# Two transformer blocks on one core: adding the attention mask in TensorE and reading shifted scores from the banks

## The chip, the cores and the metric

The kernel runs on one core of a Trainium2 chip. The metric is device time in microseconds (us), the median of several executions. Times inside the kernel come from one profiled execution and count from the start of its span.

## What is computed

The reference runs two transformer blocks over 512 tokens of width 1024. The part that matters here is the sliding-window attention of the first block: 8 query heads of width 64 in 2 groups that share keys and values, blocks of 128 queries against 256 keys (the previous block of 128 and their own), a causal window of 128, and one extra logit (the sink) per head.

```
s = einsum('bnqhgd,bnkhd->bnhgqk', qb, kw) * scale          # scale = 64 ** -0.5
valid = (kpos <= qpos) & (qpos - kpos < WINDOW) & (kpos >= 0)
s = where(valid, s, -inf)
probs = softmax(concatenate([s, sink]))[..., :-1]
o = einsum('bnhgqk,bnkhd->bnqhgd', probs, vw)
```

Beside it stand a gated delta rule, two MLP-like stages, retention, differential attention and a mixture of experts; none of them is touched.

## The kernel before

The kernel is a chain of blocks. In each, every engine has its own instruction list, semaphores order them, and no engine goes into the next block before all are through with the one at hand. The block of the attention (L717 to L910) follows the projections.

**Units.** Eight units `AU[i] = (n, g)`: block n of 128 queries, group g of four heads. `qT` holds the rotated queries, feature major, two heads to 128 partitions; `kT` holds each group's keys twice, in partitions 0 to 63 and 64 to 127, with a block of zeros in front. `windows` (in the tile `c_attn`) holds two masks of 128x256, zero or -1e30; `ident` (in the tile `cbase`) is the identity.

**TensorE** (L735 to L795). `scores(i)` makes four products of 64 rows by 256 columns, one per head: h even uses partitions 0 to 63 and bank 2(i%2), h odd partitions 64 to 127 and bank 2(i%2)+1; two units' scores have two banks each. Then per round of the loop: `scores(i + 1)`, eight 128x128 transposes of the probabilities of unit i into banks 4 and 5 (L783, after the exponential), `turn_out(i - 1)` (two transposes of the output, L765), eight products with the values (L792, after ScalarE has copied the transposes out at L900). At the front, `scores(0)` and `scores(1)` stand between two groups of four sums of squares for the delta rule's norms (L741); a single logarithm on ScalarE (L893, the last of three) needs the second group, and ScalarE comes to the first exponential (L878) behind it.

**VectorE** (L818 to L871). `shifted(i)` scales the scores and adds the mask (L829, two instructions, one per bank, from banks into `att_s`), takes each row's maximum (L834), the larger of it and the sink (L836), subtracts it (L838) and forms the sink's gap (L839); then it scales rows for the delta rule (L842, from unit 2 on). Behind it come `low(i - 2)` (L860) and `normalised(i - 1)` (L849, L851, L855).

**Semaphores.** `soft = Steps(..., "mask", "max", "sink", "shift", "gap")` counts VectorE's five steps per unit. `scores(i)` waits for "mask" of unit i - 2, when its banks have been read; ScalarE's exponential (L878) waits for "shift".

Of the kernel before, what the change touches and what calls it, by code (L numbers as in the profile page):

```python
# [17 lines left out]
ALU = mybir.AluOpType  # L18
ACT = mybir.ActivationFunctionType
AX = mybir.AxisListType.X  # L20

P = 128
# [7 lines left out]
AH, AKV, AHD = 8, 2, 64  # L30
# [97 lines left out]
def build(nc, IN, out):  # L128
    ctx = ExitStack()
    with ctx:  # L130
# [7 lines left out]
        def early(name):  # L138

            early_sems.append(early_ctx.enter_context(nc.semaphore(name)))  # L140
            return early_sems[-1]
# [13 lines left out]
        def place(name, at, shape, dtype=F32):  # L155
            n = int(np.prod(shape[1:]))
            assert at + n <= slab_floats, (name, at + n)
            names[name] = nc.alloc_sbuf_tensor_at(name, shape, dtype, offset=base + 4 * at)
            return names[name]
# [19 lines left out]
        ident, ones = cbase[:, 0:P], cbase[:, P:2 * P]  # L179
# [12 lines left out]
        ps = ctx.enter_context(nc.psum_tensor("ps", [P, 8, T], F32))  # L192
# [280 lines left out]
        with phase() as block:  # L473
            @block.sync
            def _(sp):
                sp.dma_start(cbase[:], IN["k_base"][:, 0:4 * P]).then_inc(consts_in, 16)
                for t in range(TT):
                    sp.dma_start(x_tok[:, t, :], IN["x"][0, t * P:t * P + P, :]).then_inc(x_in, 16)
                stream_in(sp, 0)
# [57 lines left out]
        qT = place("qT", o_arena, [P, TT, T])  # L537
# [11 lines left out]
        windows = c_attn[:, 2 * T + 5 * P:2 * T + 9 * P].rearrange("p (w n) -> p w n", w=2)  # L549
        o_at = o_arena + 3232 + 2176  # L550
        kT = place("kT", o_at, [P, AKV, P + T])
# [7 lines left out]
        sink_in, rope_done = early("sink_in"), early("rope_done")  # L559
        sinks = place("sinks", o_at + 5440, [P, AH])  # L560
        score_pe, turn_pe, value_pe = early("score_pe"), early("turn_pe"), early("value_pe")
        soft = Steps(early("soft_dve"), "mask", "max", "sink", "shift", "gap")
        out_dve = Steps(early("out_dve"), "den", "inv", "norm")
        att_o = place("att_o", o_arena + 16640, [P, 2, 4, AHD])
        out_turn, key_pad, kv_out = early("out_turn"), early("key_pad"), early("kv_out")
# [151 lines left out]
        with phase() as block:  # L717
# [6 lines left out]
            def att_turned(i):  # L724
                return ps[:, 7, 2 * P * (i % 2):2 * P * (i % 2) + 2 * P].rearrange("p (a n) -> p a n", n=P)
# [8 lines left out]
            @block.tensor  # L734
            def _(pe):  # L735
                for g in range(AKV):
                    nc.tensor.matmul(ps[:, 5 + 2 * g, :], dup[:, 2 * g, :], k_raw[:], start=True, stop=True)
                    nc.tensor.matmul(ps[:, 4 + 2 * g, :], dup[:, 2 * g + 1, :], k_raw[:], start=True, stop=True).then_inc(rope_pe, 1)

                def sums(r):  # L740
                    nc.tensor.matmul(ps[:, r % 8, :], ones, l2_t[:, r, :], start=True, stop=True).then_inc(l2_sum, 1)  # L741
                pe.wait_ge(l2_sq, 8)
                for r in range(4):
                    sums(r)

                def scores(i):
                    n, g = AU[i]
                    if i >= 2:
                        pe.wait_ge(*soft.at("mask", i - 2))
                    else:  # L750
                        pe.wait_ge(l2_inv, i + 1)
                    for j in range(4):
                        h = 4 * g + j
                        r = slice(AHD * (h % 2), AHD * (h % 2) + AHD)
                        last = nc.tensor.matmul(ps[:, 2 * (i % 2) + h % 2, 2 * P * (j // 2):2 * P * (j // 2) + 2 * P],
                                                qT[r, h // 2, n * P:n * P + P], kT[r, g, n * P:n * P + 2 * P],
                                                start=True, stop=True)
                    last.then_inc(score_pe, 1)

                def turn_out(i):  # L760
                    pe.wait_ge(*out_dve.at("norm", i))
                    if i >= 1:
                        pe.wait_ge(att_lo, i)
                    for a in range(2):
                        last = nc.tensor.transpose(att_turned(i)[:, a], att_o[:, i % 2, 2 * a:2 * a + 2, :].rearrange("p j n -> p (j n)"), ident)  # L765
                    last.then_inc(out_turn, 1)

                pe.wait_ge(key_pad, 1)
                pe.wait_ge(rope_done, TT + AKV)
                scores(0)  # L770
                for i, (n, g) in enumerate(AU):
                    if i + 1 < len(AU):
                        scores(i + 1)
                    if i == 0:
                        for r in range(4, 8):
                            sums(r)
                        pe.wait_ge(l2_inv, 3)
                    pe.wait_ge(*soft_act.at("exp", i))
                    if i >= 1:
                        pe.wait_ge(turn_act, 2 * i)  # L780
                    for j in range(4):
                        for kb in range(2):
                            last = nc.tensor.transpose(ps[:, 4 + j // 2, (2 * (j % 2) + kb) * P:(2 * (j % 2) + kb + 1) * P],  # L783
                                                       att_s[:, i % 2, j, kb * P:kb * P + P], ident)
                        if j % 2:
                            last.then_inc(turn_pe, 1)
                    if i >= 1:
                        turn_out(i - 1)
                    pe.wait_ge(turn_act, 2 * i + 2)
                    for j in range(4):  # L790
                        for kb in range(2):
                            last = nc.tensor.matmul(att_out[:, j], att_t[:, i % 2, 2 * j + kb, :], v_tok[:, n + kb, g, :],  # L792
                                                    start=kb == 0, stop=kb == 1)
                    last.then_inc(value_pe, 1)
                turn_out(len(AU) - 1)  # L795

            @block.vector
            def _(dve):
# [16 lines left out]
                def columns(i):  # L815
                    return (att_v[:, i % 2, 4 * q:4 * q + 4] for q in range(6))

                def shifted(i):  # L818
                    n, g = AU[i]
                    s = att_s[:, i % 2]  # L820
                    row_max, gap, esink, total, den, inv = columns(i)
                    dve.wait_ge(score_pe, i + 1)
                    if i >= 2:
                        dve.wait_ge(turn_pe, 2 * i - 2)

                    for par in range(2):
                        src = ps[:, 2 * (i % 2) + par, :].rearrange("p (a n) -> p a n", n=2 * P)
                        dst = s.rearrange("p (a b) n -> p b a n", b=2)[:, par]
                        ins = nc.vector.scalar_tensor_tensor(dst, src, AHD ** -0.5,  # L829
                                                             windows[:, min(n, 1)].unsqueeze(1).to_broadcast([P, 2, 2 * P]),  # L830
                                                             ALU.mult, ALU.add)
                    ins.then_inc(soft.sem, 1)
                    dve.wait_ge(*soft.at("mask", i))
                    nc.vector.tensor_reduce(row_max, s, AX, ALU.max).then_inc(soft.sem, 1)  # L834
                    dve.wait_ge(*soft.at("max", i))
                    nc.vector.tensor_tensor(row_max, row_max, sinks[:, 4 * g:4 * g + 4], ALU.max).then_inc(soft.sem, 1)  # L836
                    dve.wait_ge(*soft.at("sink", i))
                    nc.vector.tensor_tensor(s, s, row_max.unsqueeze(2).to_broadcast([P, 4, 2 * P]), ALU.subtract).then_inc(soft.sem, 1)  # L838
                    nc.vector.tensor_tensor(gap, sinks[:, 4 * g:4 * g + 4], row_max, ALU.subtract).then_inc(soft.sem, 1)  # L839
                    for r in L2_AT[i]:  # L840
                        dve.wait_ge(l2_inv, 4 + r // 4)
                        nc.vector.scalar_tensor_tensor(delta_in[:, r, :], delta_in[:, r, :], P ** -0.5 if r < 4 else 1.0, l2_t[:, r, :],  # L842
                                                       ALU.mult, ALU.mult)
# [19 lines left out]
                for i in range(len(AU)):  # L863
                    shifted(i)
                    if i >= 2:
                        low(i - 2)
                    if i >= 1:
                        normalised(i - 1)
# [1865 lines left out]
```

## Time and profile before

| | us |
|---|---|
| median of 3 runs | 2287.79 (2287.36 to 2289.43) |
| the profiled execution | 2286.8 |
| its span | 2285.0 |
| TensorE busy, share of the span | 2025.9, 89% |
| VectorE busy | 1325.3, 58% |
| ScalarE busy | 903.0, 40% |
| mean granted TensorE clock | 0.941 of 2.4 GHz |
| the attention units | 190.2 to 251.0 of the span |

Start and duration in the timeline are in microseconds. PE is TensorE's matmul, PEld its weight load, DVE VectorE, ACT ScalarE, POOL GpSimd. "128x512 f32<-128x512 f32" is the output's and the input's shape; for TensorE "64*128" is rows by columns of the weights. The bracket at a row's end is the idle time of the engine before it and what ended it; "issue" is a wait for nothing that the profile shows. A matmul's duration reaches to the end of its tail, which overlaps the next one's.

### The profile page before, as it was taken

The page shows a single profiled execution, that of the slowest core. Times are in us where ns is not written, and L with a number is a line of the kernel's source. Part 1 is how long each engine was busy: PE and PEld are TensorE (multiplying, and loading weights), DVE is VectorE, ACT ScalarE, POOL GpSimd, SP SyncE. Part 2 cuts the span into 40 slices and gives each one's busy share as a digit, 9 for nine tenths or more (in the row PEclk, how much of TensorE's full clock was granted, in tenths as well). Part 3 has the DMA queues.
Part 4 walks back from the last instruction along what each step waited for, and adds up shares of the span by engine and source line. Part 5 has one row for each costly group of instructions (what it writes and reads, how often), then busy time and mean ns, then how long its engine had stood idle before and what let it go on. Part 6 is the DMA issues. An engine that isn't in the chain of part 4 may idle for free. (4 is left out here: it accounts for less than half of the span.)

```text
span 2285.0 us, 24130 instructions
## 1 busy us (share of the span) xinstructions
PE 2025.9 (89%) x8922; PEld 1609.6 (70%) x8922; DVE 1325.3 (58%) x1370; ACT 903.0 (40%) x962; POOL 578.3 (25%) x285
## 2 busy tenths in 40 slices
PE   4998878899999696999998887997899999999991
PEld 3875766688888575767876564885687787777871
DVE  4436664557564257415026253256588888888984
ACT  3104214423223223123001314114678778777862
POOL 2651002100000052524654150650012132212212
PEclk7998889899999797999999898998899999999995
DMA  4221010455552121223224224213499999999983
GB/s 136 94 92 42 21 28 19 159 191 203 176 192 83 55 74 47 90 101 105 98 92 154 86 94 149 92 37 121 148 364 364 362 353 361 358 348 360 372 311 138
DMA packets 175370, 381.16 MB, mean 167 GB/s; under 512 B 21253, under 2 KB 23588, under 8 KB 175166
## 3 DMA queue, kind: packets, MB, share of 16 engines
q1 hardware_dynamic: 161040, 345.80, 42.9%
q10 hardware_dynamic: 8206, 25.28, 3.2%
q0 software_dynamic: 6048, 9.03, 1.1%
q8 instruction: 52, 0.85, 0.2%
q14 instruction: 24, 0.20, 0.0%
HBM read 351.39 MB, written 41.68 MB: 172 GB/s over the span
## 5 line engine op out<-in xcount | busy, mean ns | idle before, releaser
L2606 DVE TENSOR_TENSOR m_lo<-m_raw,m_hi 128x2048 fp32r<-128x2048 f32 x204 | 457.9, 2283 | 8.8 <-ACT m_hi L2546 8.4
L2546 ACT ACTIVATE m_hi<-m_raw 128x2048 fp32r<-128x2048 f32 x204 | 390.3, 1920 | 117.4 <-DMA m_raw<-in_w_exp_gate_dram 82.7
L263 PE MATMUL ps<-xhi,whi 128*128 128x512 f32 x1000 | 398.6, 399 | 31.7 <-DVE xlo L431 12.5
L264 PE MATMUL ps<-xlo,whi 128*128 128x512 f32 x1000 | 393.1, 393 | 0.0
L265 PE MATMUL ps<-xhi,wlo 128*128 128x512 f32 x1000 | 392.6, 393 | 0.0
L240 POOL TENSOR_SCALAR whi<-raw 128x2048 fp32r<-128x2048 f32 (+1 forms) x66 | 124.8, 1891 | 1029.0 <-PE ps L265 1016.2
L242 POOL TENSOR_TENSOR wlo<-raw,whi 128x2048 fp32r<-128x2048 f32 (+1 forms) x66 | 303.1, 4592 | 5.5
L263 PEld LDWEIGHTS ps<-xhi,whi 128*128 128x128 f32 x1000 | 189.9, 190 | 84.5 <-issue 32.3
L263 PE MATMUL ps<-m_hi,xt_hi 128*128 128x512 f32 x544 | 219.7, 404 | 24.0 <-DVE xt_lo L2611 16.0
L265 PEld LDWEIGHTS ps<-xhi,wlo 128*128 128x128 f32 x1000 | 190.1, 190 | 40.3
L264 PEld LDWEIGHTS ps<-xlo,whi 128*128 128x128 f32 x1000 | 190.4, 190 | 39.8 <-issue 1.5
L264 PE MATMUL ps<-m_lo,xt_hi 128*128 128x512 f32 x544 | 216.1, 397 | 0.0
L265 PE MATMUL ps<-m_hi,xt_lo 128*128 128x512 f32 x544 | 215.7, 396 | 0.0
L263 PE MATMUL ps<-yhi,whi 128*128 128x512 f32 x400 | 157.4, 393 | 9.1 <-DVE wlo L259 6.6
L264 PE MATMUL ps<-ylo,whi 128*128 128x512 f32 x400 | 156.8, 392 | 0.0
L265 PE MATMUL ps<-yhi,wlo 128*128 128x512 f32 x400 | 156.7, 392 | 0.0
L2479 POOL TENSOR_TENSOR p_col<-p_col 128x1 f32<-128x1 f32 x34 | 63.2, 1860 | 306.4 <-ACT y_out L2565 306.4
L263 PEld LDWEIGHTS ps<-m_hi,xt_hi 128*128 128x128 f32 x544 | 103.5, 190 | 52.1 <-issue 29.5
L259 DVE TENSOR_TENSOR wlo<-raw,whi 128x2048 fp32r<-128x2048 f32 (+1 forms) x32 | 72.1, 2257 | 107.7 <-ACT whi L252 107.1
L252 ACT ACTIVATE whi<-raw 128x2048 fp32r<-128x2048 f32 (+1 forms) x32 | 60.3, 1886 | 173.7 <-PE ps L265 173.7
L265 PEld LDWEIGHTS ps<-m_hi,xt_lo 128*128 128x128 f32 x544 | 103.7, 191 | 23.6
L264 PEld LDWEIGHTS ps<-m_lo,xt_hi 128*128 128x128 f32 x544 | 103.9, 191 | 22.0
(438 smaller groups left out, 3089.6 us busy)
## 6 DMA issues: line engine op xcount, KB each, us to landing
m_raw<-in_w_exp_gate_dram SPq DMA_DIRECT2D x68, 1024.0 KB, 7.3
m_raw<-in_w_exp_up_dram SPq DMA_DIRECT2D x68, 1024.0 KB, 7.3
m_raw<-in_w_exp_down_dram SPq DMA_DIRECT2D x68, 1024.0 KB, 6.9
raw<-in_w_in_dram SPq DMA_DIRECT2D x42, 1024.0 KB, 5.2
ada_w<-in_w_ada_dram ACTq DMA_DIRECT2D x48, 512.0 KB, 4.1
y_rows<-hT SPq DMA_DIRECT2D x39, 512.0 KB, 5.1
raw<-in_w_up_dram SPq DMA_DIRECT2D x16, 1024.0 KB, 5.7
raw<-in_w_down_dram SPq DMA_DIRECT2D x16, 1024.0 KB, 5.0
```

Source lines behind the costliest of these rows:

```text
L240: nc.gpsimd.tensor_scalar(whi[:, s, 0:w], raw[:, r, 0:w], 1.0, 1.0, ALU.mult, ALU.mult).then_inc(split_hi, 1)
L242: nc.gpsimd.tensor_tensor(wlo[:, s, 0:w], raw[:, r, 0:w], whi[:, s, 0:w].bitcast(F32), ALU.subtract).then_inc(split_done, 1)
L252: nc.scalar.activation(whi[:, s, 0:w], raw[:, r, 0:w], ACT.Copy).then_inc(split_hi, 1)
L259: nc.vector.tensor_tensor(wlo[:, s, 0:w], raw[:, r, 0:w], whi[:, s, 0:w].bitcast(F32), ALU.subtract).then_inc(split_done, 1)
L263: nc.tensor.matmul(o, lh, rh, start=start, stop=False)
L264: nc.tensor.matmul(o, lh, rl, start=False, stop=False)
L265: return nc.tensor.matmul(o, ll, rh, start=False, stop=stop)
L2479: nc.gpsimd.tensor_tensor(p_col[:, 2:3], p_col[:, 0:1], p_col[:, 1:2], ALU.add)
L2546: nc.scalar.activation(m_hi[s][:], m_raw[s][:], ACT.Copy).then_inc(m_split, 1)
L2606: nc.vector.tensor_tensor(m_lo[s][:], m_raw[s][:], m_hi[s][:].bitcast(F32), ALU.subtract).then_inc(m_low, 1)
```

## The change

The mask is added on TensorE: each score product is followed by a second one into the same bank columns, with the identity as weights and the mask as the moving operand. VectorE then takes the row maximum from the banks directly; the sink step also scales it; and two scaled subtractions write the shifted scores into `att_s`. The separate mask pass is gone, and `scores(i)` waits for "shift" of unit i - 2 in place of "mask".

```diff
-        soft = Steps(early("soft_dve"), "mask", "max", "sink", "shift", "gap")
+        soft = Steps(early("soft_dve"), "max", "sink", "shift", "gap")
...
                     if i >= 2:
-                        pe.wait_ge(*soft.at("mask", i - 2))
+                        pe.wait_ge(*soft.at("shift", i - 2))
...
-                        last = nc.tensor.matmul(ps[:, 2 * (i % 2) + h % 2, 2 * P * (j // 2):2 * P * (j // 2) + 2 * P],
-                                                qT[r, h // 2, n * P:n * P + P], kT[r, g, n * P:n * P + 2 * P],
-                                                start=True, stop=True)
+                        o = ps[:, 2 * (i % 2) + h % 2, 2 * P * (j // 2):2 * P * (j // 2) + 2 * P]
+                        nc.tensor.matmul(o, qT[r, h // 2, n * P:n * P + P], kT[r, g, n * P:n * P + 2 * P], start=True, stop=False)
+                        last = nc.tensor.matmul(o, ident, windows[:, min(n, 1)], start=False, stop=True)
...
+                    raw_s = ps[:, 2 * (i % 2):2 * (i % 2) + 2, :].rearrange("p b (a n) -> p b a n", n=2 * P)
+                    by_bank = row_max.rearrange("p (a b) -> p b a", b=2)
+                    nc.vector.tensor_reduce(by_bank, raw_s, AX, ALU.max).then_inc(soft.sem, 1)
+                    dve.wait_ge(*soft.at("max", i))
+                    nc.vector.scalar_tensor_tensor(row_max, row_max, AHD ** -0.5, sinks[:, 4 * g:4 * g + 4], ALU.mult, ALU.max).then_inc(soft.sem, 1)
+                    dve.wait_ge(*soft.at("sink", i))
                     for par in range(2):
-                        src = ps[:, 2 * (i % 2) + par, :].rearrange("p (a n) -> p a n", n=2 * P)
-                        dst = s.rearrange("p (a b) n -> p b a n", b=2)[:, par]
-                        ins = nc.vector.scalar_tensor_tensor(dst, src, AHD ** -0.5,
-                                                             windows[:, min(n, 1)].unsqueeze(1).to_broadcast([P, 2, 2 * P]),
-                                                             ALU.mult, ALU.add)
+                        ins = nc.vector.scalar_tensor_tensor(s.rearrange("p (a b) n -> p b a n", b=2)[:, par], raw_s[:, par], AHD ** -0.5,
+                                                             by_bank[:, par].unsqueeze(2).to_broadcast([P, 2, 2 * P]), ALU.mult, ALU.subtract)
                     ins.then_inc(soft.sem, 1)
-                    dve.wait_ge(*soft.at("mask", i))
-                    nc.vector.tensor_reduce(row_max, s, AX, ALU.max).then_inc(soft.sem, 1)
-                    dve.wait_ge(*soft.at("max", i))
-                    nc.vector.tensor_tensor(row_max, row_max, sinks[:, 4 * g:4 * g + 4], ALU.max).then_inc(soft.sem, 1)
-                    dve.wait_ge(*soft.at("sink", i))
-                    nc.vector.tensor_tensor(s, s, row_max.unsqueeze(2).to_broadcast([P, 4, 2 * P]), ALU.subtract).then_inc(soft.sem, 1)
```

On TensorE, in the round of the loop that makes the scores of unit 2 and the transposes of unit 1 (`kT`, `qT` are the score product's tiles; `c_attn`, `cbase` those of the mask and the identity), "-" is before and "+" the change:

```order
 L792 MATMUL ps<-v_tok,att_t 128x65 x8
-L755 MATMUL ps<-kT,qT 128x256 x4
+L756 MATMUL ps<-kT,qT 128x256
+L757 MATMUL ps<-c_attn,cbase 128x256
+L756 MATMUL ps<-kT,qT 128x256
+L757 MATMUL ps<-c_attn,cbase 128x256
+L756 MATMUL ps<-kT,qT 128x256
+L757 MATMUL ps<-c_attn,cbase 128x256
+L756 MATMUL ps<-kT,qT 128x256
+L757 MATMUL ps<-c_attn,cbase 128x256
 L783 MATMUL ps<-cbase,att_s 128x128 x8
```

Four score products in a row have become four pairs in which a 64-row product and a 128-row product take turns; the transposes behind them stand where they stood. On VectorE, the part of unit 3, before:

```order
L829 SCALAR_TENSOR_TENSOR att_s<-ps,c_attn 128x2x256 x2
L834 TENSOR_REDUCE att_v<-att_s 128x4
L836 TENSOR_TENSOR att_v<-att_v,sinks 128x4
L838 TENSOR_TENSOR att_s<-att_s,att_v 128x1024
L839 TENSOR_TENSOR att_v<-sinks,att_v 128x4
L842 SCALAR_TENSOR_TENSOR delta_in<-delta_in,l_t 128x512
L860 TENSOR_TENSOR xlo<-ps,xhi 128x2x128
```

and in the change:

```order
L828 TENSOR_REDUCE att_v<-ps 128x2x2
L830 SCALAR_TENSOR_TENSOR att_v<-att_v,sinks 128x4
L833 SCALAR_TENSOR_TENSOR att_s<-ps,att_v 128x2x256 x2
L836 TENSOR_TENSOR att_v<-sinks,att_v 128x4
L839 SCALAR_TENSOR_TENSOR delta_in<-delta_in,l_t 128x512
L857 TENSOR_TENSOR xlo<-ps,xhi 128x2x128
```

The pass over 1024 columns of `att_s` (L838) has no counterpart, and the maximum comes first, from `ps`.

## Rows read from the trace of the kernel before

**Rows 1.** The page, busy time of each engine over the span.

```profile
PE 2025.9 (89%) x8922; PEld 1609.6 (70%) x8922; DVE 1325.3 (58%) x1370; ACT 903.0 (40%) x962; POOL 578.3 (25%) x285
```

**Rows 2.** Windows: length, busy of PE, PEld, DVE, ACT, POOL, clock, DMA share, GB/s.

```profile
190.20:250.97 60.77, 45.99 (x281) 36.34 (x280) 44.49 (x88) 28.21 (x45) 0.00 (x0) 0.86 0.01 2
...
196.30:199.79 3.49, 0.02 (x1) 0.00 (x0) 3.22 (x5) 3.40 (x3) 0.00 (x0) 1.00 0.00 0
199.79:210.03 10.24, 8.50 (x37) 7.19 (x38) 1.60 (x5) 5.04 (x7) 0.00 (x0) 0.50 0.01 2
...
230.00:233.00 3.00, 1.41 (x14) 1.01 (x11) 2.93 (x8) 1.33 (x3) 0.00 (x0) 1.00 0.00 0
...
233.90:240.70 6.80, 6.74 (x30) 5.80 (x31) 5.93 (x13) 1.44 (x4) 0.00 (x0) 0.50 0.00 0
```

**Rows 3.** Timeline of the front: start, duration, engine, line, operation.

```profile
190.29 2.41 PE L755 MATMUL ps<-kT,qT 64*128 64x256 f32 x16
...
192.62 3.70 PE L741 MATMUL ps<-l_t,cbase 128*128 128x512 f32 x8
...
196.36 1.97 ACT L893 ACTIVATE l_t<-ps,small 128x2048 f32<-128x2048 f32 x1 [4.86 <-PE ps L741]
...
200.84 1.94 PE L783 MATMUL ps<-cbase,att_s 128*128 128x128 f32 x8 [4.52 <-ACT att_v L880]
...
207.07 2.08 PE L755 MATMUL ps<-kT,qT 64*128 64x256 f32 x8
...
209.08 1.53 PE L783 MATMUL ps<-cbase,att_s 128*128 128x128 f32 x8
```

**Rows 4.** Timeline of the later units and the block's end.

```profile
209.20 1.29 DVE L829 SCALAR_TENSOR_TENSOR att_s<-ps,c_attn 128x512 f32<-128x512 f32 x2 [1.12 <-PE ps L755]
...
219.14 1.13 PE L755 MATMUL ps<-kT,qT 64*128 64x256 f32 x8
...
220.20 1.09 PE L783 MATMUL ps<-cbase,att_s 128*128 128x128 f32 x8
...
221.83 1.22 DVE L834 TENSOR_REDUCE att_v<-att_s 128x4 f32<-128x1024 f32 x1
...
222.03 2.00 PE L792 MATMUL ps<-v_tok,att_t 128*128 128x65 f32 x16 [0.52 <-ACT att_t L900]
...
223.28 1.22 DVE L838 TENSOR_TENSOR att_s<-att_s,att_v 128x1024 f32<-128x1024 f32 x1
...
223.96 1.13 PE L755 MATMUL ps<-kT,qT 64*128 64x256 f32 x8
...
239.69 1.29 DVE L829 SCALAR_TENSOR_TENSOR att_s<-ps,c_attn 128x512 f32<-128x512 f32 x2 [0.70 <-PE ps L755]
...
244.83 1.09 PE L783 MATMUL ps<-cbase,att_s 128*128 128x128 f32 x8 [0.93 <-ACT att_s L878]
...
251.32 1.80 POOL L1003 MEMSET inv_a<- 128x2048 f32 x1 [65.46 <-POOLq L717]
```

**Rows 5.** Groups of VectorE by form: a reduction that reads banks.

```profile
L1963 DVE TENSOR_REDUCE dif_v<-ps 128x2 f32<-128x1024 f32 x4 | 4.9, 1225 | 0.1
```

**Rows 6.** The score products' line, and short timelines around changes of height.

```profile
L755 PE MATMUL ps<-kT,qT x64: 376/376/792, 190.3 to 239.0; 64*128 64x256 f32 x64
...
213.60 0.38 PE L755 MATMUL ps<-kT,qT 64*128 64x256 f32 x2
...
192.31 0.38 PE L755 MATMUL ps<-kT,qT 64*128 64x256 f32 x2
...
192.62 0.19 PEld L741 LDWEIGHTS ps<-l_t,cbase 128*128 128x128 f32 x1 [0.33 <-issue]
...
192.62 0.30 PEld L741 LDWEIGHTS ps<-l_t,cbase 128*128 128x128 f32 x2 [0.33 <-issue]
...
16.54 0.26 PE L530 MATMUL ps<-cbase,vec_rows 111*128 111x111 f32 x1
...
16.73 0.14 PEld L531 LDWEIGHTS ps<-cbase,conv_rows 48*128 48x128 f32 x1 [0.16 <-issue]
```

## The prediction

> **What bounds the kernel now.** I read the page first: TensorE is busy 89% of the span and VectorE 58% [rows 1]. That is an average over many stages, and the change touches one, so the windows view comes next. The attention units run from 190.2 to 251.0 us, 60.8 us of 2285; in them VectorE is busy 44.5 us and TensorE 46.0 us, with no transfers to speak of [rows 2]. What is won or lost there passes on one to one: GpSimd has been idle for 65 us when the end of the block lets it into the next one at 251.32 [rows 4], and no transfer holds anything back. The same view shows TensorE's clock: 1.2 GHz (0.50) from 199.79 to 210.03 and from 233.90 to 240.70, 2.4 GHz (1.00) in between, as in 230 to 233 [rows 2]. Before the first fall TensorE had done almost nothing since 196.30 (0.02 us of 3.49).
>
> The timeline says who waits. Its front is a chain over three engines: scores of units 0 and 1 (16 records from 190.29), sums of squares (192.62), ScalarE's logarithm on them (196.36) and its first exponential, the transposes of unit 0 (200.84) [rows 3]. After that VectorE hardly pauses: from L829 of the third unit (209.20) to that of the eighth (239.69) go 30.5 us, 6.1 us a unit [rows 4]. TensorE waits in between, and its shortest round is from one scores' start to the next: 223.96 - 219.14 = 4.82 us, made of 1.06 of scores (to 220.20), 1.83 to the values (ScalarE's two evictions lie in it) and 1.93 of values [rows 4]. So VectorE bounds the six later units, with some 1.3 us of slack on TensorE.
>
> **VectorE's part.** The mask pass (two L829, 1.29 us) and the subtraction (L838, 1.22 us) become one pair of scaled subtractions of the old L829 form: 1.29 us [rows 4]. The maximum stays; it now reads banks. The reduction elsewhere that reads 1024 floats from banks takes 1225 ns, L834 from SBUF 1.22 us [rows 4, 5]: no change. The tiny L836 becomes a scalar_tensor_tensor on the same four columns, which I leave at the same cost. One unit loses 1.22 us and one step of the chain: 6.1 becomes 4.9 us. If nothing else moved, the eight units would win up to 8 x 1.22 = 9.8 us.
>
> **TensorE's part.** Per unit come four identity products, 128x256 fp32 with 128 rows. Every fp32 product shows as two records, passes (64 for 32 products) [rows 6]. Eight passes of 512 columns took 3.70 us with 0.11 of first weight load and 0.16 of last tail [rows 3], 0.43 us each, so I take 0.215 us for 256 columns: four products, eight passes, 1.72 us.
>
> The score products lose something too. They use 64 rows, even heads the lower half and odd heads the upper, and the trace shows the halves working together: two passes begin together at 213.60 [rows 6], and all eight last 1.13 us [rows 4], load and tail included: (1.13 - 0.11 - 0.16) / 4 = 0.215 us a pair. The change puts an identity product, which needs all 128 rows, behind each of them; no two heads' passes can pair. Eight single passes are 1.72 us instead of 0.86. Together 12 more slots: 12 x 0.215 = 2.58 us.
>
> The third term is the alternation of 64 and 128 rows. Two places show what it costs, one each way. After the last pair of unit 1 (192.31, slot over at 192.53) the weights of the first sum load at 192.62, though no semaphore stands between ("issue"); the second load starts 0.11 behind the first (two end in 0.30, one in 0.19), which is what a load costs where nothing covers it. 0.09 + 0.11 = 0.20 us to the next useful column, where equal shapes follow without a gap [rows 6]. A 48-row load waits until 16.73 for nothing that the profile names, 0.19 behind the start of the 111-row product ahead of it (16.54), though loads otherwise start with the product ahead [rows 6]. I take 0.20 us for a change either way. A unit had two (in and out), and now has eight (in, then after each product but the last): 6 x 0.20 = 1.20 us.
>
> Sum: 2.58 + 1.20 = 3.78 us per unit at 2.4 GHz. Bounds: 1.72 if score passes still somehow pair and changes are free; 2.58 if the changes are free; 4.3 if each change takes the whole tail of a 256-column record (0.38 - 0.215 = 0.16 instead of 0.09). The Trainium skill ("TensorEngine Tiling (Array Packing)", Key Properties) says that changing the tiling mode, not merely the tile, drains TensorE. By that rule the third term exists, which the two places agree with; a sum made without it would give the 13 us rival below.
>
> **Adding up along the path.**
> 1. Front: two units' scores stand ahead of the sums, 2 x 3.78 = +7.6 us. VectorE's first two shifts end long before ScalarE comes to them, so its saving is worth nothing here. Unit 0's transposes start at 208.4.
> 2. Unit 2's scores come at 1.2 GHz. The pause ahead of the transposes is as long as before, so I keep the fall, and the recovery 9.2 us behind their start (200.84 to 210.03) [rows 2, 3], now 217.6. The scores start at 214.6. A round of them at low clock took 2.01 us against 1.06 (207.07 to 209.08) [rows 3], so the new 1.06 + 3.78 = 4.84 us would take 9.2. In 3.0 us a third is done, the rest takes 3.2: 6.2 instead of 2.0, +4.2. Unit 1's transposes start at 220.9, not 209.08.
> 3. Units 2 to 6: the round becomes 4.82 + 3.78 = 8.60 us, above VectorE's 4.9, which is now the one that waits. Five rounds: 263.9 for the transposes of unit 6. TensorE pauses less than 1 us in a round, so I expect no second fall.
> 4. Unit 7: its scores end about 264.1. From L829 to the transposes, exponential included, its chain now takes 244.83 - 239.69 = 5.14 us; less 1.22 that is 3.92, transposes at 268.0. Now 244.83 [rows 4]: +23.2 us. The tail to 251.32 is as before.
>
> Profiled execution: 2286.8 + 23.2 = 2310.0; its time is 1.0 below the median, so the forecast against the median is **2311.0 us**, slower by 1.0%. A difference under 0.2% (4.6 us) could not be told from none.
>
> **Rivals.**
> *The changes of height are free* (they overlap, or the chip hides them in an accumulation group). For it: no row shows them inside a group of one bank. Against: the two places outside. 2.58 per unit: front 5.2, unit 2 some +2.8 (unit 1's transposes at 217.1), rounds 7.4 (254.1), unit 7 at 258.2: +13.4, 2301.
> *More low clock.* For it: the clock fell at 233.90 although no pause there was long; only the busy share was low (1.41 of 3.00 us in 230 to 233) [rows 2]. Against: TensorE will be fuller. Unit 2's scores wholly at 1.2 GHz cost +3.0, a second stretch of 6.8 us in a loop that TensorE bounds +3.4: 2317. With the upper bound of the changes (+0.5 a round, some +4) 2321.
> *Not slower.* One mechanism: the added passes vanish into TensorE's slack in the rounds. It decides at 6.1 - 4.82 = 1.3 us added per unit: below that VectorE's saving shows, and the rounds shrink from 6.1 towards 4.9 us. But eight identity passes alone are 1.72 us: front +3.4, unit 2 +1.9, rounds 6.54, unit 7 at 251.2, +6.4: 2294. Only if on top the two low stretches (17 us) went away, worth up to 8.5 us, would it end at 2286. For it: the clock has such stretches and more work may keep it up. Against: the pause at 196.3 that precedes the first one stays, and pairing through a 128-row product is impossible as far as any row shows.
> *The change doesn't do what it says* in that the bank reads are slow: they lie in a VectorE with 3.7 us of slack per round, so even 1 us more would not show but in unit 7.
>
> **How the numbers follow.** Forecast (2306 to 2315) 0.66; changes free or half as dear (2298 to 2306) 0.12; more low clock or dearer changes (2315 to 2323) 0.12; the 2294 of the third rival (2292.4 to 2298) 0.03; within 0.2% 0.04; faster 0.03. Slower by over 0.2% is the sum of the first four, 0.93. The range takes in the forecast, the 2301 rival and the low-clock case at 2317, with a little for where the clock's stretches fall in the blocks behind: 2300 to 2319.
>
> **What would show it.** In the profile after: the identity product's line with 64 records; score records starting singly, 0.2 us or more apart; the first weight load of every product of L756 and L757 behind a gap that "issue" ends; the second four sums (L741) some 7.6 us later; scores to transposes about 4.8 us in the rounds; VectorE waiting for the scores in every unit, some 3 us each, and its busy time in the stage down by about 10 us; the block's end near 274.5. The prediction is wrong if score records still come in twos, if rounds are under 7.5 us, or if VectorE still runs without a pause.

## The result and the profile after

| | median us | range | runs |
|---|---|---|---|
| before | 2288.61 | 2287.36 to 2290.27 | 4 |
| changed | 2310.68 | 2309.51 to 2315.36 | 4 |

The ratio is 1.0100, with a 95% interval of 1.0082 to 1.0117: 22 us slower, between 19 and 27. The forecast was 2311.0 in a range of 2300 to 2319.

The profiled execution has a span of 2307.7 us against 2285.0. First the attention units as a window of their own, then the stretch of low clock and the rounds behind it (columns as in [rows 2]: length, busy time of PE, PEld, DVE, ACT, POOL, clock, DMA share, GB/s).

```profile
190.20:278.69 88.49, 77.38 (x345) 49.74 (x344) 35.34 (x80) 28.29 (x45) 0.00 (x1) 0.88 0.01 2
206.66:227.14 20.48, 17.69 (x54) 11.96 (x54) 3.80 (x9) 7.61 (x12) 0.00 (x0) 0.50 0.00 0
228.60:278.30 49.70, 44.44 (x240) 30.06 (x238) 25.36 (x60) 15.49 (x30) 0.00 (x0) 1.00 0.00 1
```

Against [rows 2], VectorE's busy time in the units fell from 44.49 to 35.34 us, TensorE's rose from 45.99 to 77.38. VectorE did less, TensorE took over. The low clock lasted 20.48 us instead of 10.24, and the next stretch began only at 278.3, 0.4 us before the block's end.

The timeline of the changed kernel's front, to be laid beside [rows 3] (start, duration, engine, line):

```profile
190.44 0.70 PE L756 MATMUL ps<-kT,qT 64*128 64x256 f32 x2
191.07 0.70 PE L757 MATMUL ps<-c_attn,cbase 128*128 128x256 f32 x2
191.70 0.70 PE L756 MATMUL ps<-kT,qT 64*128 64x256 f32 x2
...
200.39 3.60 PE L741 MATMUL ps<-l_t,cbase 128*128 128x512 f32 x8
208.50 1.94 PE L783 MATMUL ps<-cbase,att_s 128*128 128x128 f32 x8 [4.52 <-ACT att_v L877]
...
214.73 1.22 PE L756 MATMUL ps<-kT,qT 64*128 64x256 f32 x2
...
222.78 1.22 PE L757 MATMUL ps<-c_attn,cbase 128*128 128x256 f32 x2
223.80 1.91 PE L783 MATMUL ps<-cbase,att_s 128*128 128x128 f32 x8
```

Product follows product every 0.63 us, which is two slots and a change of height: 2 x 0.215 + 0.20. The second four sums start at 200.39 instead of 192.62, 7.8 us later. Unit 0's transposes are at 208.50 instead of 200.84 (+7.7). Unit 2's scores lie wholly at low clock: 214.73 to 223.80, 9.1 us.

One round in the middle, for [rows 4]:

```profile
237.30 0.70 PE L756 MATMUL ps<-kT,qT 64*128 64x256 f32 x2
...
242.22 1.04 PE L783 MATMUL ps<-cbase,att_s 128*128 128x128 f32 x8
242.42 1.23 DVE L828 TENSOR_REDUCE att_v<-ps 128x4 f32<-128x1024 f32 x1 [4.12 <-PE ps L757]
...
244.00 2.00 PE L792 MATMUL ps<-v_tok,att_t 128*128 128x65 f32 x16 [0.52 <-ACT att_t L897]
...
278.69 1.80 POOL L1000 MEMSET inv_a<- 128x2048 f32 x1 [92.67 <-POOLq L717]
```

The next scores start at 245.93, so the round is 8.63 us, and VectorE, which hardly paused before, waits for the scores in each of them, 4.12 us here and 3.9 on average. The waits of the stretch from 228 to 272 name the small gaps too (waited for, in total, times, longest):

```profile
DVE att_v L828 <- PE ps L757: 19.4, 5, 4.1
PEld ps L757 <- issue: 6.6, 20, 0.3
PEld ps L756 <- issue: 5.0, 15, 0.3
```

35 weight loads, seven in each of five units, came after 0.33 us of idle time with nothing named as the reason. They are the seven changes of height inside a unit; the eighth, into its first score product, shows no such gap. The price of a change is not the 0.33 us of an idle weight load but what the spacing of the products gives, the 0.20 us above. The reduction from the banks takes 1.23 us, the old one 1.22 [rows 4].

The block ends at 278.69 instead of 251.32 [rows 4], 27.4 us later, though the spans differ by 22.7. The rest of the kernel, before and after, in two windows each; before:

```profile
251.32:1640.00 1388.68, 1241.16 (x5408) 981.94 (x5409) 655.17 (x851) 363.86 (x514) 347.33 (x108) 0.94 0.31 105
1640.00:2285.00 645.00, 583.18 (x2545) 470.44 (x2544) 542.03 (x318) 472.13 (x343) 145.51 (x143) 0.96 0.91 334
```

and after:

```profile
278.69:1667.37 1388.68, 1241.01 (x5408) 982.36 (x5409) 655.16 (x851) 363.76 (x514) 347.33 (x108) 0.94 0.31 105
1667.37:2307.70 640.33, 581.95 (x2545) 469.81 (x2543) 541.92 (x318) 471.43 (x342) 150.91 (x143) 0.96 0.92 336
```

Both first windows hold 5408 matmul records, and one copy of ScalarE beside their ends (`m_hi<-m_raw`) starts at 1639.91 before and at 1667.26 after: 27.35 us apart, where the block's ends are 27.37 apart. So nothing is lost or regained in between. The 4.7 us come from the last stage, the mixture of experts, which moves 334 and 336 GB/s with the DMA engines over 90% busy. That stage varies between executions of one kernel as well (below), and no run ties these 4.7 us to the change.

### The profile page after: what moved, and what is told of

It is laid out like the page before. It is cut to its first block and busy times, and to the rows that moved or that the text cites. A ratio compares the mean times of both kernels' runs of the same rounds, so it can differ in the third digit from the quotient of the medians.

```text
span 2307.7 us, 24250 instructions
## 1 busy us (share of the span) xinstructions
PE 2055.7 (89%) x8986; PEld 1622.7 (70%) x8986; DVE 1315.9 (57%) x1362; ACT 902.3 (39%) x962; POOL 583.6 (25%) x285
```

## The experiments

The theory is the prediction's: per unit, TensorE pays 0.215 us for each slot of 256 fp32 columns and 0.20 us more for each change between 64 and 128 rows; rounds are 4.82 us plus what comes on top of 4 slots and 2 changes. The rivals vary this. The block's end (GpSimd's first instruction in the next block) is read from each kernel's profile; times are compared with the kernel before on the same chip, whose median was 2284.4 to 2286.1.

A caution for comparing block ends: the profiles already differ when they reach the block. Some have a short low-clock stretch at 183 to 186 (before, changed, e_onehalf, e_nomask, e_before_front), the others do not, and the first four sums of squares then start at 186.5 to 186.9 in the former and at 184.4 to 185.9 in the latter. Where this matters, the time from the start of these sums to the block's end is given: 64.56 us before (186.76 to 251.32), 91.77 us in the changed kernel (186.92 to 278.69).

### e_again: the changed kernel once more

> The changed kernel once more. Its first profile lost 27.4 us up to the end of the block, where the median over runs lost 22.1 us; in it TensorE's clock was low from 206.66 to 227.14. My theory: how long the clock stays low behind the pause at 204 differs from one execution to the next; with a low stretch of 10.2 us as in the kernel before the block ends near 274.5, with 20.5 us near 278.7, and the median over runs lies between. Rival: the block always ends at 278.7 and the mixture of experts behind it gets some 5 us faster because it starts later.

Measured: 2310.00 us against 2285.85, ratio 1.0112 (1.0089 to 1.0135). The windows of its low stretch and the rest of the block, and the block's end:

```profile
207.00:224.10 17.10, 16.15 (x49) 10.39 (x47) 3.09 (x7) 5.31 (x8) 0.00 (x0) 0.50 0.00 0
224.20:275.30 51.10, 46.17 (x254) 31.80 (x254) 26.30 (x64) 17.35 (x33) 0.00 (x0) 1.00 0.00 1
...
276.03 1.80 POOL L1000 MEMSET inv_a<- 128x2048 f32 x1 [90.24 <-POOLq L717]
```

17.1 us of low clock this time, 20.5 in the first profile; the scores also began 1.9 us earlier, because the short low stretch at 183 was missing. So the block's end does move between executions (276.0 and 278.7), as the theory said, but in neither profile was the stretch as short as the 10.2 us expected for 274.5. From the sums to the block's end the two profiles are 91.05 and 91.77 us. Behind the block the rest took 2308.0 - 276.0 = 2032.0 us here, 2029.0 in the first profile and 2033.7 before, so that part varies too. But not because it starts later, as the rival had it: in e_first, whose block ends at 257.00, it took 2024.2.

### e_serial: two changes of height instead of eight, scores meant not to pair

The mask goes first, one product of 512 columns per bank (it opens the accumulation), then the four scores, the even heads ahead of the odd ones:

```diff
...
+                    for par in range(2):
+                        nc.tensor.matmul(ps[:, 2 * (i % 2) + par, :].rearrange("p (a n) -> p a n", n=2 * P), ident,
+                                         windows[:, min(n, 1)].unsqueeze(1).to_broadcast([P, 2, 2 * P]), start=True, stop=False)
+                    for j in (0, 2, 1, 3):
+                        last = score(j, False, j >= 2)
```

> The mask comes first (two identity products of 512 columns, one per bank), then the four score products with the two even heads ahead of the two odd ones, so that they cannot pair but the row height changes only twice per unit (in and out) instead of eight times. Slots of 256 columns: 15 (8 for the mask, 8 for the scores, one of which may pair at the middle). My theory (a slot costs 0.215 us, a change of height 0.20 us more): the round is 4.82 + 11 x 0.215 = 7.2 us against 8.63, the block ends near 267.5 instead of 278.7. Rival (changes cost nothing by themselves, every added fp32 pass costs 3.81 / 12 = 0.32 us): the round is 4.82 + 11 x 0.32 = 8.3 us, the block ends near 276.

Measured: 2289.89 against 2284.37, ratio 1.0019 (1.0006 to 1.0032), rounds of 6.60 us, block end 256.14. Neither theory gave 6.6. A round's rows of this kernel, and the start of its scores in a narrow window:

```profile
231.36 1.14 PE L756 MATMUL ps<-kT,qT 64*128 64x256 f32 x8
232.43 1.09 PE L790 MATMUL ps<-cbase,att_s 128*128 128x128 f32 x8
...
231.36 0.49 PE L756 MATMUL ps<-kT,qT 64*128 64x256 f32 x2
```

The eight passes still take 1.14 us and still start in twos. The order did not make them serial: an upper-half product two places back in the program starts with the first lower-half one. So this kernel has 12 slots, not 15, and 4.82 + 8 x 0.215 = 6.54 is what the theory gives for that. The experiment missed its aim, serial scores; e_onehalf takes it up.

### e_first: mask first, scores in their old order

The same with `for j in range(4)`: even and odd heads take turns.

> Mask first as two identity products of 512 columns, then the four score products in their old order: they pair, 12 slots, two changes of height. My theory: the round is 4.82 + 8 x 0.215 = 6.5 us, still above the 6.1 us of the kernel before, the block ends near 262. Rival (0.32 us per added pass): 7.4 us, near 269. Against e_turns2 it differs by two changes alone: 0.4 us a round by my theory, nothing by the rival.

Measured: 2290.12 against 2284.37, ratio 1.0030 (1.0019 to 1.0042), rounds of 6.60 us, block end 257.00. Two rounds begin at these rows:

```profile
223.79 1.93 PE L760 MATMUL ps<-c_attn,cbase 128*128 128x512 f32 x4
...
230.39 1.93 PE L760 MATMUL ps<-c_attn,cbase 128*128 128x512 f32 x4
```

The rival's 7.4 falls. The block's end was expected near 262: the low stretch was 13.6 us long here, not 20.5 as in the changed kernel's profile, and the sums ahead of the block started 2.5 us earlier.

### e_turns2: four changes of height

`score(j)` makes a head's score product, `masked(j)` the identity product on the same columns.

```diff
...
-                    for j in range(4):
+                    for half in range(2):
+                        for j in (2 * half, 2 * half + 1):
+                            score(j, True)
+                        for j in (2 * half, 2 * half + 1):
+                            last = masked(j)
```

> Two score products, their two identity products, then the other two and theirs: the scores pair again (12 slots), the height changes four times per unit. My theory: the round is 4.82 + 8 x 0.215 + 2 x 0.20 = 6.9 us, the block ends near 265.5. Rival (0.32 us per added pass, changes free): 4.82 + 8 x 0.32 = 7.4 us, near 269. Second rival (a 128-row product beside them keeps the scores from pairing): 16 slots, 7.8 us.

Measured: 2291.36 against 2284.37, ratio 1.0036 (1.0022 to 1.0049), rounds of 7.00 us, block end 261.31. The rows of one round:

```profile
226.25 0.70 PE L756 MATMUL ps<-kT,qT 64*128 64x256 f32 x4
226.88 1.13 PE L760 MATMUL ps<-c_attn,cbase 128*128 128x256 f32 x4
227.94 0.70 PE L756 MATMUL ps<-kT,qT 64*128 64x256 f32 x4
228.57 1.13 PE L760 MATMUL ps<-c_attn,cbase 128*128 128x256 f32 x4
```

Four passes of 64 rows in the time that two took: they pair. Against e_first, with the same slots, two changes cost 7.00 - 6.60 = 0.40 us, 0.20 each, where the rival had nothing. The second rival's 7.8 falls as well. The block's end missed its 265.5 on the same side as in e_first, with 10.2 us of low clock.

### e_onehalf: all scores from the lower half

```diff
...
-                        r = slice(AHD * (h % 2), AHD * (h % 2) + AHD)
+                        r = slice(0, AHD)
```

on top of e_first; the odd heads get the scores of the even heads' data.

> As e_first (mask first in two products, two changes of height), but all four score products read partitions 0 to 63, so that they cannot run beside each other; the odd heads so get the scores of the even heads' data. My theory (e_serial kept its pairs because the halves run ahead of each other): slots 8 + 8 = 16, the round is 4.82 + 12 x 0.215 = 7.4 us, 0.8 us above e_first's 6.60. Rival (pairing is worth nothing, and it was the six changes that cost 2.03 us of the 3.81): 6.6 us.

Measured (one time, 2298.35): rounds of 7.45 us, block end 265.56.

```profile
221.43 1.93 PE L760 MATMUL ps<-c_attn,cbase 128*128 128x512 f32 x4
223.29 1.99 PE L767 MATMUL ps<-kT,qT 64*128 64x256 f32 x8
225.21 1.09 PE L793 MATMUL ps<-cbase,att_s 128*128 128x128 f32 x8
```

Eight passes of one half take 1.99 us, of two halves 1.13. Pairing is worth 7.45 - 6.60 = 0.85 us a round, four slots of 0.21; the rival's 6.6 falls.

The five kernels set the three terms apart:

| kernel | slots | changes | round | against | gives |
|---|---|---|---|---|---|
| before, shortest | 4 | 2 | 4.82 | | |
| e_first | 12 | 2 | 6.60 | before: 8 slots | 0.22 a slot |
| e_onehalf | 16 | 2 | 7.45 | e_first: 4 slots | 0.21 a slot |
| e_turns2 | 12 | 4 | 7.00 | e_first: 2 changes | 0.20 a change |
| changed | 16 | 8 | 8.63 | e_onehalf: 6 changes | 0.20 a change |

### e_nomask: VectorE's part alone

The four identity products are left out.

> The VectorE part of the change alone: the identity products are left out, so the mask is not added at all and the attention runs over all 256 keys. My theory: VectorE bounds the rounds with 1.22 us less, 6.1 becomes 4.9 us, TensorE's own shortest round is 4.82; the block ends near 244 instead of 251.3, the kernel is some 7 us faster than before. Rival (the saving on VectorE is worth nothing because a chain over ScalarE and TensorE sets the rounds): 6.1 us a round, block end 250 or later.

Measured: 2278.27 against 2284.37, ratio 0.9973 (0.9960 to 0.9986), 6.1 us faster. The last rounds are 4.82 us long, TensorE's shortest round, and VectorE's saving shows. Two score rows in a row, the clock and the block's end:

```profile
226.74 1.14 PE L756 MATMUL ps<-kT,qT 64*128 64x256 f32 x8
231.57 1.14 PE L756 MATMUL ps<-kT,qT 64*128 64x256 f32 x8
...
199.10:219.60 20.50, 17.83 (x76) 14.90 (x76) 7.29 (x17) 10.97 (x16) 0.00 (x0) 0.50 0.00 1
219.60:246.90 27.30, 23.10 (x181) 19.49 (x180) 21.99 (x53) 13.18 (x27) 0.00 (x0) 1.00 0.00 1
...
248.13 1.80 POOL L1005 MEMSET inv_a<- 128x2048 f32 x1 [62.30 <-POOLq L717]
```

The end was expected at 244; the low stretch was 20.5 us instead of 10.2, which slowed two rounds (8.26 and 5.65 us). The sign and the rounds are the theory's.

### e_fill: unused work in TensorE's pause

```diff
                         pe.wait_ge(l2_inv, 3)
+                        for _ in range(3):
+                            nc.tensor.matmul(ps[:, 6, :], ones, l2_t[:, 4, :], start=True, stop=True)
```

> The changed kernel with three unused 512-column fp32 products (2.6 us) on TensorE where it waits for the first exponential, results thrown away. My theory: a fuller TensorE keeps the clock up, unit 2's scores take 4.9 us instead of 9.1 and the block ends up to 8 us earlier, near 271. Rival (the 2 us of pause left ahead of them are enough to lose the clock): low clock from about 207 as before, end at 275 to 279, or later by up to 0.5 us.

Measured: 2305.06 against 2285.85, ratio 1.0097 (1.0070 to 1.0125). The clock from 200 to 269, the filler, and the end:

```profile
200.00:269.00 69.00, 59.99 (x316) 39.91 (x314) 31.05 (x73) 26.95 (x44) 0.07 (x1) 0.99 0.00 1
...
203.89 2.84 PE L779 MATMUL ps<-l_t,cbase 128*128 128x512 f32 x6 [2.06 <-ACT l_t L892]
206.57 1.04 PE L785 MATMUL ps<-cbase,att_s 128*128 128x128 f32 x8
...
268.93 1.80 POOL L1002 MEMSET inv_a<- 128x2048 f32 x1 [83.37 <-POOLq L717]
```

The low stretch is gone, all rounds are 8.63 us, the first included, and the block ends 7.1 us earlier than in e_again. From the sums (184.76) to the block's end are 84.17 us, against 91.05 and 91.77 in the two profiles of the changed kernel: low clock cost them 6.9 and 7.6 us. Against the kernel before (64.56 us, with 17.0 us of low clock in them) the change costs the block 19.6 us even with the clock up throughout. What the filler is worth in time is less sure than in the profile: 5 us between the medians, with overlapping intervals.

### e_f32r: a cheaper mask

The masks and the identity are copied to fp32r tiles at the block's start (two copies on VectorE), and the mask goes first:

```diff
+                nc.vector.tensor_copy(win_r[:], windows).then_inc(mask_r, 1)
+                nc.vector.tensor_copy(eye_r[:], ident).then_inc(mask_r, 1)
...
+                        nc.tensor.matmul(ps[:, 2 * (i % 2) + par, :].rearrange("p (a n) -> p a n", n=2 * P), eye_r,
+                                         win_r[:, min(n, 1)].unsqueeze(1).to_broadcast([P, 2, 2 * P]), start=True, stop=False)
```

> Mask first, two products of 512 columns, with identity and mask as fp32r copies (one pass each, two copies on VectorE at the block's start, 0.9 us in its wait for the keys). A pass of 512 columns in fp32r takes 0.23 us in this kernel's linear stages. My theory: 0.46 us added instead of 3.78, the round is 5.3 us, above VectorE's 4.9 and below the 6.1 of the kernel before; the block ends near 248 instead of 251.3 and the kernel is some 3 us faster than before. Rival (a change of precision between products costs like a change of height, 0.2 us or more each way): the round is 5.7 us, end near 251, no gain.

Measured: 2281.60 against 2285.85, ratio 0.9984 (0.9969 to 1.0000), rounds of 5.34 us, block end 248.51. The rounds match, and no price for the change of precision shows beyond 0.06 us. The gain is at the edge of what can be told: the interval reaches 1.0000, and of the 2.8 us by which the block ends earlier 1.6 lie ahead of it (sums at 185.20). Part of what the rounds gave went into the front, where TensorE waited for the keys that the copies had held up. Two rounds, and that wait:

```profile
220.28 0.71 PE L763 MATMUL ps<-win_r,eye_r 128*128 128x512 f32 x2
225.63 0.70 PE L763 MATMUL ps<-win_r,eye_r 128*128 128x512 f32 x2
...
190.52 0.70 PE L763 MATMUL ps<-win_r,eye_r 128*128 128x512 f32 x2 [1.72 <-DVE kT L592]
```

### e_best and e_before_front: the best version, and the kernel before with its front

e_best is e_f32r with the copies on ScalarE, the second four sums ahead of unit 1's scores, and the three unused products:

```diff
+                nc.scalar.activation(win_r[:], windows, ACT.Copy).then_inc(mask_r, 1)
+                nc.scalar.activation(eye_r[:], ident, ACT.Copy).then_inc(mask_r, 1)
...
                 for i, (n, g) in enumerate(AU):
+                    if i == 0:
+                        pe.wait_ge(l2_inv, 2)
+                        for r in range(4, 8):
+                            sums(r)
                     if i + 1 < len(AU):
                         scores(i + 1)
...
```

> As e_f32r, with the two fp32r copies on ScalarE (in e_f32r they held VectorE's key rotation and TensorE waited 1.7 us for it), the second four sums ahead of the scores of unit 1 instead of behind them, and three unused products where TensorE waits for the first exponential. My theory: each piece shortens the front chain: 1.7 us, then another 1.7 us, and a clock that stays up saves 3.8 us in the first round; rounds stay at 5.3 us; the block ends near 241.5 against 248.5 of e_f32r and 251.3 of the kernel before, the kernel is 0.4% (some 9 us) faster than before. Rival (the front's order is worth nothing since ScalarE's logarithm waits for the clock-bound sums anyway, and the filler delays the transposes): end at 246 or later.

> The kernel before (mask on VectorE) with the same two edits at the front: sums ahead of the scores of unit 1, and the three unused products. It shows what of e_best's gain is the mask's. My theory: front 1.1 us and the first low-clock stretch 3 to 4 us shorter, rounds as before at 5.7 to 6.5 us, the block ends near 246.5, so that 5 us of e_best's gain are the mask's. Rival (all of e_best's gain is the front's): block end within 1 us of e_best's.

Measured: e_best 2273.24 against 2286.11, ratio 0.9949 (0.9932 to 0.9965); e_before_front 2283.56, ratio 0.9982 (0.9968 to 0.9997). Windows and end of e_best:

```profile
182.00:240.70 58.70, 51.53 (x317) 36.04 (x315) 40.99 (x90) 32.32 (x54) 3.48 (x1) 1.00 0.12 41
...
240.84 1.80 POOL L1017 MEMSET inv_a<- 128x2048 f32 x1 [55.37 <-POOLq L720]
```

and of e_before_front:

```profile
213.10:219.90 6.80, 6.80 (x32) 5.86 (x31) 4.79 (x10) 1.75 (x3) 0.00 (x0) 0.50 0.00 0
219.90:240.40 20.50, 15.79 (x121) 12.75 (x119) 19.68 (x39) 8.48 (x17) 0.00 (x0) 1.00 0.00 1
240.40:257.50 17.10, 13.36 (x59) 12.40 (x60) 6.10 (x22) 4.12 (x8) 3.55 (x2) 0.50 0.00 1
...
250.86 1.80 POOL L1007 MEMSET inv_a<- 128x2048 f32 x1 [65.22 <-POOLq L717]
```

e_best ends its block at 240.84 with the full clock up to 240.7, 10.5 us ahead of the kernel before (2.1 of them ahead of the block), and is 12.9 us faster. It is the fastest kernel of the study. The front alone did less than expected (250.86, not 246.5): unit 1's transposes came 4.5 us earlier than before (204.55, not 209.08), but the clock fell at 213.1 and 240.4 instead, and the gain went. The rival (all of e_best's gain is the front's) falls by the block's end, and the two intervals do not overlap: by the medians the kernel with the mask on TensorE is 10.3 us faster than the one with the same front.

How much of that is the mask's own work and how much a clock that stayed up is not settled, but the profiles set a bound. Their block ends are 10.0 us apart. 1.9 us lie ahead of the block, and some 5.6 us in two pieces that e_before_front ran at low clock: a round of 8.15 us against 5.34, and 9.24 us against 6.49 from the last transposes to the block's end. That leaves some 2.5 us for the rounds (5.67 us on average in the four at full clock from unit 1's transposes on, against 5.34) and the last unit. And three of the twelve executions of e_before_front took 2272.7 to 2276.6 us, as little as e_best's six (2271.6 to 2278.9).

## Why the prediction was right

**Bound and slack.** VectorE bounded the rounds and the change freed it: e_nomask shows both, 4.82 us rounds and 6 us of gain. But the slack of 1.3 us on TensorE was put too high. The 30.5 us for five units take in one at low clock, from this row of the kernel before to 239.69:

```profile
232.65 1.28 DVE L829 SCALAR_TENSOR_TENSOR att_s<-ps,c_attn 128x512 f32<-128x512 f32 x2
```

The four units ahead of it took (232.65 - 209.20) / 4 = 5.86 us each, so the slack is 1.0 us, and VectorE needs about 4.6 us a unit after the change, not 4.9. The forecast did not suffer, since TensorE sets the new rounds either way. e_f32r's 0.5 us more fits in the slack; e_first's 1.8 us more does not (6.60 against 5.86) and loses.

**TensorE's 3.78 us.** Measured 8.63 - 4.82 = 3.81 us. All three parts stand: the slots of the identity, the lost pairing (0.85 a unit) and the six changes of height (1.18 a unit). The upper bound was added up slightly wrong: 2.58 + 6 x 0.27 is 4.2 us, not 4.3. The Trainium skill's sentence on changing the tiling mode ("TensorEngine Tiling (Array Packing)", Key Properties) gives no number; the runs agree that a change costs time, 0.20 us here.

**The front.** +7.7 us at unit 0's transposes, expected +7.6.

**Unit 2 at low clock.** This step was mis-sized. The prediction kept the recovery 9.2 us behind the first transposes; the low stretch was 20.5 us long, the scores took 9.1 us and not 6.2, and the round behind them another 1.2 us too much (223.80 to 233.59, 9.79 us). Unit 1's transposes came at 223.80 (expected 220.9), the block ended at 278.7 (expected 274.5). That was the prediction's low-clock rival in its first half. Its second half, another stretch in the rounds, did not come in either profile. Why the stretch was longer than before stays open.

**Rounds and unit 7.** Five rounds, four of 8.63 us (expected 8.60); from unit 6's to unit 7's transposes 4.09 us (268.11 to 272.20; expected 4.1).

**The total.** The forecast hit 2310.7 within 0.3 us, but partly by luck: in the profiled execution 4.2 us more at low clock met 4.7 us less in the mixture of experts. The medians, with neither at an extreme, give 22 and 24 us; the 23.2 of the sum lies between. That the two errors would cancel was not foreseen.

**What was to be seen.** 64 records of the identity, products that start singly, the sums 7.8 us later and the drop of VectorE's busy time (9.2 us against 10) came, and the unnamed gaps at seven changes in eight. VectorE waited 3.9 us a round where some 3 were expected; the prediction's own figures give 8.60 - 4.9 = 3.7.

## What to carry to other kernels

Before moving work to a matmul beside half-height products, count slots and changes of height, not multiplications: beside the mask's own 1.7 us a unit, alternating 64 and 128 rows cost 1.2 us here and breaking up pairs that had run at double rate 0.86. The same mask, put first as one wide product per bank and in the one-pass type, took 0.5 us instead of 3.8. The kernel then was some 4 us faster than before instead of 22 slower, at the edge of the noise, and 13 us faster with the front put in order and the clock up. And look at the slack of the receiving engine per round (here 1.0 us at full clock) before its busy share.

## What was not expected of the hardware

- Half-height passes pair across other products. With both lower-half products ahead of both upper-half ones in the program, the upper half still began with the first pass of the lower (two records from 231.36) and eight passes took 1.14 us. As far as the trace shows, the two halves go through their own products; program order between them did not hold the second half back.
- The low-clock stretch that follows the same pause on TensorE (196 to 201 before, 204 to 208 after) lasted 10.2 us in five profiles (before, e_serial, e_turns2, e_onehalf, e_f32r), 13.6 in e_first, 17.1 in e_again and 20.5 in two (changed, e_nomask), and was absent with 2.7 us of unused products in the pause. Filling the pause in the kernel before did not keep the clock: it fell at 213.1 and 240.4 instead. What decides when it falls and how long it stays low was not settled.
- The rest of the kernel, from the block's end to the span's end, took between 2024 and 2034 us over all twelve profiles, which is more than most of the differences measured here. That is why the medians of equal kernels are less sharp than the block's end.
